# RWKV-7 chunk products: full 128x128 matmuls with block masks instead of packed 64x64 blocks

### What does this kernel compute?

```python
def rwkv7_mixer(r, d_w, k, v, d_a, d_g, w0, w_decay_up, a0, w_aicl_up, w_gate_lora_up,
                k_k, k_a, r_k, ln_x_w, ln_x_b, out_dtype):
    ...
    decay = jnp.exp(-jnp.exp(w.astype(f32)))
    a = jax.nn.sigmoid((a0 + d_a @ w_aicl_up).astype(f32))
    ...
    kk = kk / jnp.maximum(jnp.sqrt(jnp.sum(kk * kk, axis=-1, keepdims=True)), 1e-12)
    k = k.astype(f32) * (1.0 + (a - 1.0) * k_a.astype(f32))
    r_h, k_h, v_h, w_h, a_h = heads(r), heads(k), heads(v), heads(decay), heads(a)
    b_h = kk * a_h

    def step(state, inp):
        r_t, w_t, k_t, v_t, kk_t, b_t = inp
        sa = jnp.einsum('bhvk,bhk->bhv', state, -kk_t)
        state = (state * w_t[:, :, None, :] + sa[..., None] * b_t[:, :, None, :]
                 + v_t[..., None] * k_t[:, :, None, :])
        return state, jnp.einsum('bhvk,bhk->bhv', state, r_t)
    ...
    _, ys = lax.scan(step, jnp.zeros((B, H, N, N), f32), xs)
    ...
```

### What was edited?

The 64x64 blocks of a token tile are no longer packed; each tile and head has a full 128x128 matrix whose off-diagonal 64x64 blocks are masked to zero. The masks grow from 64 to 128 columns, and so do all tiles of this stage. The scores are made with 256 and 128 columns at a time, a group of products (`four`) is four matmuls of 128x128 by 128 columns instead of eight of 64x64 by 64 columns, the transposes are made by TensorE's transpose instead of a matmul with the identity, and the chunk steps contract over 128 partitions instead of 64. Evictions and masked operations cover twice as many elements.

```diff
--- before.py
+++ after.py
@@ -182,8 +182,8 @@
 CON = {}
 _n = 0
 
-for _name, _cols in [("head64", 128), ("perm128", 128), ("perm64", 128), ("up_strict64", CH), ("up_incl64", CH),
-                     ("lo_diag16", CH), ("up_diag16", CH), ("lo_in32", CH), ("lo_in64", CH), ("ident64", CH), ("reset", 256),
+for _name, _cols in [("head64", 128), ("perm128", 128), ("perm64", 128), ("up_strict64", 128), ("up_incl64", 128),
+                     ("lo_diag16", 128), ("up_diag16", 128), ("lo_in32", 128), ("lo_in64", 128), ("reset", 256),
                      ("cos128", 256), ("sin128", 256), ("cos64", 256), ("sin64", 256), ("ident", 128), ("ones", 128),
                      ("cum_after", 128), ("up_strict", 128), ("up_incl", 128), ("rank", 16),
                      ("iota", 128)]:
@@ -207,14 +207,12 @@
         low = j % (2 * half) < half
         put(name, np.where(low & (i == j + half), -1.0, 0.0) + np.where(~low & (i == j - half), 1.0, 0.0))
     same = lambda n: i // n == j // n
-    chunk = lambda a: np.where(i < CH, a, np.roll(a, -CH, axis=1))[:, 0:CH]
-    put("up_strict64", chunk(i < j))
-    put("up_incl64", chunk(i <= j))
-    put("lo_diag16", chunk(same(16) & (i > j)))
-    put("up_diag16", chunk(same(16) & (i < j)))
-    put("lo_in32", chunk(same(32) & ~same(16) & (i > j)))
-    put("lo_in64", chunk(~same(32) & (i > j)))
-    put("ident64", chunk(i == j))
+    put("up_strict64", same(64) & (i < j))
+    put("up_incl64", same(64) & (i <= j))
+    put("lo_diag16", same(16) & (i > j))
+    put("up_diag16", same(16) & (i < j))
+    put("lo_in32", same(32) & ~same(16) & (i > j))
+    put("lo_in64", same(64) & ~same(32) & (i > j))
     put("cum_after", i >= j)
     put("up_strict", i < j)
     put("up_incl", i <= j)
@@ -454,16 +452,16 @@
         AR = area(2 * T).rearrange("p (tt a n) -> p tt a n", tt=TT, a=2)
         BT_, KT_ = area(T), area(T)
         TOK = cube(area(6 * P), 6)
-        MBK = area(2 * T).rearrange("p (h tt a n) -> p h tt a n", h=2, tt=TT, a=2)
-        MKK = area(2 * T).rearrange("p (h tt a n) -> p h tt a n", h=2, tt=TT, a=2)
-        MAB, DA, EE, FF, DT, D2, D2T, Q_ = (cube(area(4 * CH), 4) for _ in range(8))
+        MBK = area(4 * T).rearrange("p (h tt a n) -> p h tt a n", h=2, tt=TT, a=2)
+        MKK = area(4 * T).rearrange("p (h tt a n) -> p h tt a n", h=2, tt=TT, a=2)
+        MAB, DA, EE, FF, DT, D2, D2T, Q_ = (cube(area(4 * P), 4) for _ in range(8))
         TM, GM = D2T, DT
         ZB = cube(area(2 * P), 2)
         ZP, ZT = area(P), area(P)
         W_, U_ = area(P), area(P)
         Y_, YC = area(T), area(T)
         ENDS = area(NCH)
-        YSQ, G_IN = KK2, DA.rearrange("p n a -> p (n a)")
+        YSQ, G_IN = KK2, DA[:, 0:2, :].rearrange("p n a -> p (n a)")
         ONES = KT_[:, 0:P]
         assert taken[0] <= WORK - UNIT // 2
         X0, X0SQ = cube(work[:, 0:KT * T], KT), work[:, KT * T:2 * KT * T].rearrange("p (q n) -> p q n", q=4)
@@ -910,34 +908,30 @@
                 done(mm, p, "tok")
                 act(p, "tok")
                 dve(p, "bon")
-
-                def scores(keys):
-
-                    for c in range(NCH):
-                        rows, cs = slice(64 * (c % 2), 64 * (c % 2) + 64), slice(64 * (c % 2), 64 * (c % 2) + 64)
-                        for h in range(2):
-                            hs = slice(64 * h, 64 * h + 64)
-                            o = PX[rows, 2 + h, P * (c // 2):P * (c // 2) + P].rearrange("p (a n) -> p a n", a=2)
-                            mm = pe.matmul(o, keys[hs, c * CH:c * CH + CH], AR[hs, c // 2, :, cs], start=True, stop=True)
-                    return mm
-
-                for c in range(NCH):
-                    rows, cs = slice(64 * (c % 2), 64 * (c % 2) + 64), slice(64 * (c % 2), 64 * (c % 2) + 64)
-                    for h in range(2):
-                        hs = slice(64 * h, 64 * h + 64)
-                        pe.matmul(PX[rows, h, CH * (c // 2):CH * (c // 2) + CH], AR[hs, c // 2, 0, cs],
-                                  BT_[hs, c * CH:c * CH + CH], start=True, stop=True)
-                done(scores(BT_), p, "sco")
+                for h in range(2):
+                    hs = slice(64 * h, 64 * h + 64)
+                    for tt in range(TT):
+                        ts = slice(tt * P, tt * P + P)
+                        pe.matmul(PX[:, 2 + h, 2 * P * tt:2 * P * tt + 2 * P], BT_[hs, ts],
+                                  AR[hs, tt, :, :].rearrange("p a n -> p (a n)"), start=True, stop=True)
+                        mm = pe.matmul(PX[:, h, P * tt:P * tt + P], AR[hs, tt, 0, :], BT_[hs, ts],
+                                       start=True, stop=True)
+                done(mm, p, "sco")
                 dve(p, "mb")
-                done(scores(KT_), p, "ksco")
-
-                def four(bank, left, right):
-
+                for h in range(2):
+                    hs = slice(64 * h, 64 * h + 64)
+                    for tt in range(TT):
+                        mm = pe.matmul(PX[:, 2 + h, 2 * P * tt:2 * P * tt + 2 * P], KT_[hs, tt * P:tt * P + P],
+                                       AR[hs, tt, :, :].rearrange("p a n -> p (a n)"), start=True, stop=True)
+                done(mm, p, "ksco")
+
+                def four(bank, left, right, transpose=False):
                     for n in range(4):
-                        for rows in (slice(0, CH), slice(CH, P)):
-                            o = PX[rows, bank, n * CH:n * CH + CH]
-                            r = right[rows, n, :] if right is not None else con("ident64")[rows, :]
-                            mm = pe.matmul(o, left[rows, n, :], r, start=True, stop=True)
+                        o = PX[:, bank, n * P:n * P + P]
+                        if transpose:
+                            mm = pe.transpose(o, right[:, n, :], con("ident"))
+                        else:
+                            mm = pe.matmul(o, left[:, n, :], right[:, n, :], start=True, stop=True)
                     return mm
 
 
@@ -961,7 +955,7 @@
 
                 for t, left in (("16", EE), ("32", FF)):
                     dve(p, "q" + t)
-                    four(0, Q_, None)
+                    four(0, None, Q_, transpose=True)
                     done(four(1, left, Q_), p, "t" + t)
                     act(p, "t" + t)
                     dve(p, "g" + t)
@@ -979,14 +973,14 @@
                         dve(p, f"z{c - 1}")
                         pe.matmul(PX[rows, 0, 0:P], AR[:, tt, 0, cs], z, start=True, stop=False, skip_group_check=True)
                     for h in range(2):
-                        mm = pe.matmul(PX[rows, 0, 64 * h:64 * h + 64], MKK[rows, h, tt, 0, :],
-                                       TOK[rows, tt, 64 * h:64 * h + 64], start=(c == 0), stop=(c == 0 or h == 1),
+                        mm = pe.matmul(PX[rows, 0, 64 * h:64 * h + 64], MKK[:, h, tt, 0, cs],
+                                       TOK[:, tt, 64 * h:64 * h + 64], start=(c == 0), stop=(c == 0 or h == 1),
                                        skip_group_check=True)
                     done(mm, p, f"W{c}")
                     act(p, f"W{c}")
                     for h in range(2):
-                        mm = pe.matmul(PX[rows, 1, 64 * h:64 * h + 64], Q_[rows, 2 * h + tt, :],
-                                       W_[rows, 64 * h:64 * h + 64], start=True, stop=True)
+                        mm = pe.matmul(PX[rows, 1, 64 * h:64 * h + 64], Q_[:, 2 * h + tt, cs],
+                                       W_[:, 64 * h:64 * h + 64], start=True, stop=True)
                     done(mm, p, f"U{c}")
                     act(p, f"U{c}")
                     if c == 1 and p + 1 < MT:
@@ -997,9 +991,9 @@
                     for h in range(2):
                         hs = slice(64 * h, 64 * h + 64)
                         yh = PX[hs, 3, c * CH:c * CH + CH]
-                        pe.matmul(yh, U_[rows, hs], MBK[rows, h, tt, 1, :], start=(c == 0), stop=False,
+                        pe.matmul(yh, U_[:, hs], MBK[:, h, tt, 1, cs], start=(c == 0), stop=False,
                                   skip_group_check=True)
-                        mm = pe.matmul(yh, TOK[rows, tt, hs], MKK[rows, h, tt, 1, :], start=False, stop=(c == 0 or h == 1),
+                        mm = pe.matmul(yh, TOK[:, tt, hs], MKK[:, h, tt, 1, cs], start=False, stop=(c == 0 or h == 1),
                                        skip_group_check=True)
                     if c + 1 < NCH:
                         pe.matmul(PX[:, 2, 0:P], TOK[rows, 2 + tt, :], U_[rows, :], start=True, stop=False)
@@ -1617,11 +1611,11 @@
                     dve(p - 1, "out")
                 done(act.activation(G_, G_IN, ACT.Copy), p, "g")
                 pe(p, "sco")
-                act.activation(MAB[:, 0:2, :], PX[:, 0, 0:P].rearrange("p (n a) -> p n a", n=2), ACT.Copy)
-                done(act.activation(MAB[:, 2:4, :], PX[:, 1, 0:P].rearrange("p (n a) -> p n a", n=2), ACT.Copy), p, "mab")
```

(16 more changed lines are left out.)

### Where does the old version spend its time?

How to read it: one execution, slowest core, us unless ns; L and a number is a source line. 1 busy time by engine, 2 the same in 40 slices (tenths; PEclk the granted TensorE clock), 3 DMA queues, 4 the chain that set the end, 5 groups by cost and what they waited for, 6 DMA issues and landing times.

```text
span 3120.3 us, 52395 instructions
## 1 busy us (share of the span) xinstructions
PE 3000.6 (96%) x21592; PEld 2668.4 (86%) x21592; DVE 1922.0 (62%) x2603; ACT 1537.8 (49%) x2132; POOL 160.7 (5%) x248
## 2 busy tenths in 40 slices
PE   8999999889899999999999999999999999999998
PEld 7888888767688887777999999999989989898896
DVE  6555555774777877787759844445655545445454
ACT  6444444454566666665443337654344434334343
POOL 0000000200000000000066300000000000000000
PEclk9999999989899999999999989999999999999999
DMA  6223223223688887886444434445555555545454
GB/s 231 95 96 109 104 101 106 84 91 115 236 320 317 324 321 295 306 323 228 163 166 159 154 122 164 163 179 214 189 188 192 188 189 189 189 163 189 167 187 147
DMA packets 81812, 581.94 MB, mean 187 GB/s; under 512 B 9009, under 2 KB 9265, under 8 KB 12338
## 3 DMA queue, kind: packets, MB, share of 16 engines
q1 hardware_dynamic: 79056, 566.45, 50.0%
q10 hardware_dynamic: 2530, 12.19, 1.0%
HBM read 574.41 MB, written 4.19 MB: 185 GB/s over the span
## 4 chain that ended last, share of the span: by engine, by line
PE 85%; DVE 10%; ACT 3%; issue 2%; DMA 0%; ACTq 0%; SPq 0%; DVEq 0%
PE PG L794 10%; PE PG L796 10%; PE PG L797 10%; PE PG L821 6%; PE PG L822 6%; PE PG L820 6%; PE PG L852 4%; PE PG L1232 4%; PE PG L1233 4%; PE PG L1234 4%; PE PG L853 3%; PE PG L854 3%; DVE ring_r L696 3%; PE PX L940 2%; PE PX L1284 1%
## 5 line engine op out<-in xcount | busy, mean ns | idle before, releaser
L696 DVE TENSOR_TENSOR ring_r<-ring,work_r 128x1024 fp32r<-128x1024 f32 x492 | 584.1, 1230 | 315.9 <-ACT work_r L689 312.5
L689 ACT ACTIVATE work_r<-ring 128x1024 fp32r<-128x1024 f32 x492 | 493.1, 1051 | 538.4 <-PE PG L797 291.8
L689 ACT ACTIVATE C_r<-ring 128x1024 fp32r<-128x1024 f32 x268 | 269.1, 1052 | 456.6 <-PE PG L797 333.8
L797 PE MATMUL PG<-YT_r,ring_r 128*128 128x256 f32 x1664 | 470.5, 283 | 0.0
L696 DVE TENSOR_TENSOR ring_r<-ring,C_r 128x1024 fp32r<-128x1024 f32 x268 | 319.7, 1234 | 222.0 <-ACT C_r L689 218.6
L797 PE MATMUL PG<-work_r,ring_r 128*128 128x256 f32 x1344 | 377.1, 281 | 0.0
L797 PEld LDWEIGHTS PG<-YT_r,ring_r 128*128 128x128 f32 x1664 | 317.1, 191 | 0.0
L854 PE MATMUL PG<-HT_r,ring_r 128*128 128x256 f32 x960 | 271.3, 283 | 0.0
L797 PEld LDWEIGHTS PG<-work_r,ring_r 128*128 128x128 f32 x1344 | 254.7, 190 | 0.0
L821 PE MATMUL PG<-ring_r,HT_r 128*128 128x512 f32 x624 | 246.6, 395 | 0.0
L794 PE MATMUL PG<-YT_r,C_r 128*128 128x256 f32 x832 | 239.3, 288 | 6.3 <-DVE ring_r L696 6.3
(11 more groups left out here) (650 smaller groups left out, 7189.5 us busy)
## 6 DMA issues: line engine op xcount, KB each, us to landing
ring<-weights SPq DMA_DIRECT2D x472, 1024.0 KB, 4.8
C<-weights SPq DMA_DIRECT2D x32, 1024.0 KB, 4.9
work<-weights SPq DMA_DIRECT2D x32, 1024.0 KB, 5.2
work<-xT SPq DMA_DIRECT2D x4, 512.0 KB, 7.3
XT<-x ACTq DMA_DIRECT2D x1, 2048.0 KB, 7.9
residual<-XT ACTq DMA_DIRECT2D x4, 512.0 KB, 3.0
XT<-residual ACTq DMA_DIRECT2D x1, 2048.0 KB, 11.2
result<-YT SPq DMA_DIRECT2D x8, 256.0 KB, 4.1
```

The costliest lines, as they stand in the source:

```text
L689: act.activation(w_high(u)[:, c], weights(u)[:, c], ACT.Copy).then_inc(w_hi, 1)
L696: dve.tensor_tensor(w_low(u)[:, c], weights(u)[:, c], w_high(u)[:, c].bitcast(F32), ALU.subtract).then_inc(w_lo, 1)
L797: last = pe.matmul(o, wl, high[:, k, :], start=False, stop=(n == kts - 1), skip_group_check=True)
```

### What were the times without the change?

| what | value |
|---|---|
| time before, median of 3 | 3123.54 us (3122.08 to 3127.3) |
| profiled execution: its time, its span | 3122.08 us, 3120.3 us |
| granted TensorE clock over the span | 0.984 of full |
| TensorE busy over the span | 3000.6 us (96%) |
| VectorE, ScalarE busy | 1922.0 us (62%), 1537.8 us (49%) |
| matmuls of the 64x64 groups (line 940), all pairs | first 71.1 us, last 520.1 us |
| one VectorE operation on 128x256 elements in PSUM (lines 2184, 2196) | 420 ns |
| one ScalarE copy of 128x256 out of PSUM (line 1624) | 384 ns |

### What was predicted before the run?

TensorE was taken to bound the eight head pairs: 9.2 (products) + 4.6 (scores) - 0.4 (transposes) + 0.5 (waits) = 13.9 us a pair, 111 us for eight; 3123.5 + 111 = 3234 us, range 3205 to 3262.

### Did it help?

Run time went up by 0.99%.

The changed kernel took 3154.99 us, median of four runs (3151.04 to 3159.58), against 3123.73 us before: a ratio of 1.0099, 95% interval 1.0082 to 1.0116. It is slower by 31 us. The prediction had 111 us, with 3205 us as the low end of its range.

What follows compares the result with a forecast made beforehand.

Steps and rivals of the forecast that it cites:

- What bounds the stage: Eight head pairs, about 58 us each: TensorE busy 57.17 of 58.20 us sets the end; almost all added to it shows.
- The price of a full fp32 product: Groups of products: 0.32 us per 128x128x128 matmul, 1.28 a group, 0.77 more for each of 12 groups, 9.2 a pair.
- The price of a 256-column product in the scores: Scores: 0.63 us per 256-column matmul; first scores 3.8 us instead of 0.9, second 2.5 instead of about 0.5.
- The overlap of the two heads in the scores: First scores: some 0.3 us less where the two heads' row halves meet; scores together 4.6 us more a pair.
- What the packed form paid for: Groups before the change: 64x64 products in different quadrants overlap, three groups of eight took 1.54 us, 0.51 a group.
- Transposes and waits: Per pair: two transposing groups 0.5 us instead of 1.0, 0.4 less in the sum; 0.5 us charged for waits.

### Why was the prediction wrong by a factor of 3.5?

**The main cause of the measured 31 us.** TensorE streams more in the eight pairs, 3.9 us in each. The 14 groups of a pair take 11.05 us instead of 7.71: a group of four full fp32 products takes 0.85 us, where a packed eight takes 0.61 us alone and 0.47 us behind another. The scores, first and second, take 3.31 us a pair instead of 1.43. The fill and the step W give 1.4 us back. With the products alone put back into 64x64 blocks, in tiles, masks and evictions left wide, the distance from pair to pair fell from 66.2 to 63.7 us. With scores and chunk steps put back as well it fell to 62.5 us, against 62.3 before the change.

**What bounds the stage: right.** The prediction said that TensorE sets the end and that added TensorE time shows almost in full. The wide masks and evictions keep VectorE busy for 38.5 instead of 34 us a pair. In the changed kernel TensorE waited 0.3 us for them in all, and with products, scores and chunk steps put back 2.5 us. The forecast called a pair some 58 us; its window left out the 4 us between the opening transposes and the scores, and no term of its sum rests on that.

**The price of a full fp32 product: wrong, and the largest error.** The prediction took 0.32 us from 64 records at 1473 us that took 10.34 us together. That stretch follows a TensorE idle of 3.77 us, and TensorE's granted clock was halved in its first half. The kernel before, by windows inside that stretch, these records alone:

```profile
core 0: us, PE busy (x) PEld busy (x), PEclk, DMA share, GB/s
1473.70:1476.70 3.00, 3.00 (x14) 3.00 (x15) 0.50 0.00 0
1479.50:1482.50 3.00, 2.95 (x26) 2.75 (x26) 1.00 0.00 0
```

14 records in 3 us at a granted clock of 0.50 (1.2 GHz), 26 at 1.00 (2.4 GHz): 0.43 and 0.23 us a product. The 0.32 is a mean over two clocks, and the pairs run at 1.00. The Trainium skill says the same of the clock (TensorE: Matmul & The Clock Gate, Part 1): it falls to half rate when TensorE has been idle. This trace agrees, with 0.50 behind an idle of 3.77 us. In the pairs the product measured 0.2125 us by the changed kernel's timeline, and 0.22 us when 48 more were added to each pair (3241 us in all). The error is 48 x (0.32 - 0.2125) = 5.2 us a pair, 41 of the 80 us between the forecast 111 and the measured 31.

**The price of a 256-column product in the scores: wrong.** The prediction took 0.63 us from one matmul (line 895) of the low-rank step. Its neighbours in the timeline before:

```profile
276.68 0.48 PE L893 MATMUL PX<-work 64*128 64x256 f32 x1
...
277.31 0.70 PE L895 MATMUL PX<-work 128*128 128x256 f32 x2
277.94 0.69 PE L896 MATMUL PX<-work 32*128 32x256 f32 x2
278.57 0.39 PE L852 MATMUL PG<-HT_r,work_r 128*128 128x256 f32 x1
```

It stands between products of 64 and of 32 rows, so the array's shape changes before and behind it. In the scores of the changed kernel, where the shape stays, the two records of one 256-column matmul took 0.43 us (260.35 to 260.78). The difference of 0.20 us is read as the two shape changes; that it is theirs in this place is argued from the neighbours and was not isolated, though a change to 64x64 cost 0.1 us elsewhere, as told below.

**The overlap of the two heads in the scores: missed.** The prediction granted 0.3 us for it in the first scores and nothing in the second, from no row. The second scores, four matmuls of 256 columns, took 1.07 us where they would take 1.7 in a row. In the first scores, with all four matmuls of one head issued ahead of the other's, only the first head's second token tile ran beside the second head's first, which saved about the 0.3. When the two heads were issued in turn instead, all ran in twos, and the eight matmuls took 1.51 instead of 2.24 us. Price and overlap together made the scores 4.6 us dearer in the forecast and 1.9 us in the run: 22 of the 80 us.

**What the packed form paid for: missed.** The forecast saw only that 64x64 products overlap, and priced a group at 0.51 us. Each run of them also paid when the array took on the shape and when it left it, where full ones pay neither. The single group is the clearest: 0.61 us, but only 0.47 us for each further one in the same run. Another 0.1 us shows in the fill around it (nine fill matmuls take 1.26 us between packed groups and 1.15 us between full ones). With the products put back into 64x64 blocks, four full transposes ahead of a packed group held TensorE for 0.53 us; with a full group behind them it was 0.43 us. The Trainium skill has the rule (TensorEngine Tiling (Array Packing), Key Properties): "Mode switching requires drain". The traces agree: a single packed group took 0.61 us, but each further one in the same run only 0.47 us. In a pair the twelve packed groups of products took 6.7 us, where 0.51 each makes 6.1, and the full form gave 0.9 us back in the fill and 0.45 us in W.

**Transposes and waits: small, and both off.** The forecast had 0.5 us for the two transposing groups after, against 1.0 before. The six transposes that it priced them from hold TensorE for 0.57 us, from their start to the next matmul's; that makes 0.76 us for these eight, so the 0.5 does not follow. They took 0.86 us, and 1.03 before: 0.2 us saved and not 0.4. The 0.5 us a pair charged for waits did not come. Together with the packed form's own costs these small terms make up the rest, some 17 of the 80 us.

### What carries over to other kernels?

Before a price is read from a row, read the granted clock of just that stretch and look at the shapes of its neighbours: both prices here came from rows that were true and told of another state of the engine. Packing small fp32 products into quadrants pays here, but by less than the count of columns says, since each run of packed products pays for two changes of shape; so put several groups in one run. A lone packed group still cost less here than a full one, 0.72 us with the 0.1 us in the fill against 0.85 us, but it saves only a third of what a group inside a run does. When two row halves of the array are in use, issue them in turn and not one after the other: with four matmuls of one half ahead, most of the overlap was lost.

### What was new about the hardware?

- Matmuls on different row halves start out of program order. The trace does not name the halves, so this is worked out from the times. The second scores are issued as two matmuls of head 0 and then two of head 1; all eight records took 1.07 us and start two at a time, about two full-rate streams side by side. With four matmuls of head 0 issued first, only the middle ones overlapped (259.58 to 260.35 us): a 256-column matmul of head 1 started while head 0 still had a 128-column one to start. The Trainium skill (TensorE: Matmul & The Clock Gate, Part 3) has matmuls in strict order from start to end; the starts here are not, so the measurement decides.
- An untouched loop stopped for 7.1 or for 1.7 us between rounds, in kernels that differ only 2000 us earlier; the cause stays open. The granted clock behind the long stop was 0.50, behind the short one 1.00. Stops and clock together moved the whole kernel by 16 us, half of the effect under study. A comparison by total time alone would have booked it to the change.
